# Moving small loads from GpSimd's DMA queue to ScalarE's, and reordering the start of the projection stages, in a two-model transformer kernel

## The chip, the cores and the metric

The kernel runs on one core of a Trainium2 chip. The metric is the device time of one launch in microseconds (us), the median of several runs. The engines of the core are TensorE (PE in the profile), VectorE (DVE), ScalarE (ACT), GpSimd (POOL) and SyncE (SP, which issues DMAs only). Each works through its own instruction list in order. A DMA is issued by an instruction on one of these lists, and whatever stands behind it in the same list starts after the issue.

## The reference, cut to what matters

512 tokens of width 1024 go through a first model (forgetting attention, a mixture of experts, retention, a second mixture of experts) and then through a second one (a mixer with windowed and latent attention, then a neighbourhood mixer). All is in float32. What the change touches is the start of four kinds of stage:

```python
def forgetting_attention(h, w_in, b_f, w_out):
    proj = h @ w_in
    q, k, v, gate = jnp.split(proj[..., :4 * D_MODEL], 4, axis=-1)
    f_logit = (proj[..., 4 * D_MODEL:] + b_f).astype(F32)
    cum = jnp.cumsum(jax.nn.log_sigmoid(f_logit), axis=1).transpose(0, 2, 1)
    ...
        s = s + c_b[..., :, None] - cum[..., None, :]
def retention(h, w_in, gn_gain, w_out):
    q, k, v, gate = jnp.split(proj, [H * dk, 2 * H * dk, 2 * H * dk + H * dv], axis=-1)
    q = rotary(heads(q, dk), pos)
    k = rotary(heads(k, dk), pos) * (dk ** -0.5)
    ...
def neighbourhood_latent(q, k, v, kc, vc, rpb):
        s_loc = jnp.einsum('bqhd,bkhd->bhqk', qr, kr).astype(jnp.float32) * scale + bias.astype(jnp.float32)
```

`cum` is a row per head that is added to the scores; `bias` is a table per head; `kc` and `vc` are keys and values of a context that was projected earlier in the kernel and kept in DRAM.

## The kernel before, in words

The work is a list of stages. In each stage every engine runs its own part, drains and signals; before its part it waits until all other engines have signalled the stage before (a `slack` of 1 lets an engine skip that for one other engine). Weights of 2 MB come on SP's queue into a ring of three buffers, each reloaded when its last product has been read.

**Projection stages** (`Products`) are lists of jobs. A job fills a PSUM bank by products on PE (`fill`), and then VectorE ("v") or ScalarE ("a") takes it (`take`). `needs` makes the taker wait for an earlier take, `after` makes PE wait for one, and `onto=j` lets PE add onto the bank of job j, for which PE waits until that job has been taken, as the bank's last holder.

**Sevens** computes a projection of 512 tokens by 512 columns as 2x2 blocks with seven block products instead of eight. Each product is 8 matmuls of 128x256. The sums that it needs are made by VectorE: `token_sum(1..4)` from the tokens, `weight_sums` (t1, t2, t3) from the weights. `unit` emits the products in this order: p1 (copied out by ScalarE into `P1`), p6 (needs t2), p2 (onto p1's bank, taken by ScalarE), then p7 (needs t3), p5, c21, c12. With `lead=True`, p2 comes right behind p1 and ahead of p6, and before the change it has its own bank and is taken by VectorE, which adds `P1`. `lead` is set for the first unit of the second fox stage, of retention heads 1 to 3, and of both stages of mixer c: six units.

**Fox stages** (`FoxProducts`, two, each of 8 heads): QT and KT have two extra rows for each head, ones and the cumulated decay. GpSimd sets the ones by two memsets, waits for `cum` (in the first stage) and issues 16 DMAs of one row of 2 KB each. VectorE makes `cum` through ScalarE's Exp and Ln and a scan. ScalarE has Exp and Ln first, and then its takes (`drains`), the first of which copies p1.

**Retention head 0**: token sums on VectorE first, then the products of queries (rotated by VectorE), `weight_sums`, the products of keys (rotated), and the sevens units.

**Context loads** (`FetchingProducts`: stages pa, pb0, pb1 and, as `BandProducts`, pc0 and pc1): two or three DMAs on GpSimd's queue at the start of the stage, waited for at its end.

**Neighbours** (na0, na1: attention with a bias table per head, two heads a pair, 8 units of scores a pair): tables are loaded by GpSimd (two DMAs a head, 224 KB each), GpSimd adds a window mask to them (`band`), and VectorE adds them to scores. The first four heads' tables are loaded in the projection stage ahead, the others when the first pair and the second pair are through. In each step of `Attend.act`, ScalarE copies transposed probabilities and then makes the exponential of the next unit.

**Expert stages** stream 32 x 6 MB of weights through eight buffers on SP's queue.

Of the kernel before, what the change touches and what calls it, by code (L numbers as in the profile page):

```python
# [115 lines left out]
def build(nc, io):  # L116
    ctx = ExitStack()
    with ctx:
# [505 lines left out]
        class Sevens:  # L624
# [52 lines left out]
            def unit(self, u, tokens_first, out, scale=None, func=None, then=None, lead=False):  # L677
# [33 lines left out]
                def second():  # L711
                    if not lead:
                        return p.job("a", self.fill(X(1, 0), w(1, 0), tokens_first, True), take11, units=(u,), onto=p1)
                    made = p.job("v", self.fill(X(1, 0), w(1, 0), tokens_first), taker(0, 0, self.P1), units=(u,), needs=[p1])
                    finish(0, 0, made)
                    return made
# [1619 lines left out]
        class FoxProducts(Products):  # L2336
# [16 lines left out]
            def pool(self, pool):  # L2353
                pool.memset(self.QT[64:66, :, :], 1.0).then_inc(self.ds("ones"), 1)
                pool.memset(self.KT[64:66, :, :], 1.0).then_inc(self.ds("ones"), 1)
                pool.wait_ge(self.ds("ones"), 2)
                if not self.half:
                    pool.wait_ge(self.ds("cum"), 1)
                for h in range(8):
                    g = 8 * self.half + h  # L2360
                    pool.dma_start(self.QT[64:65, h, :], self.c[g:g + 1, :]).then_inc(self.ds("laid"), 16)
                    pool.dma_start(self.KT[65:66, h, :], self.nc_[g:g + 1, :]).then_inc(self.ds("laid"), 16)
                pool.wait_ge(self.ds("laid"), 16 * 16)
# [15 lines left out]
            def act(self, act):  # L2379
                if not self.half:  # L2380
                    tmp = self.tmp[0:FOX_H]
                    act.wait_ge(self.ds("abs"), 1)
                    act.activation(tmp, tmp, ACT.Exp, scale=-1.0).then_inc(self.ds("log"), 1)
                    act.wait_ge(self.ds("log"), 1)
                    act.activation(tmp, tmp, ACT.Ln, bias=1.0).then_inc(self.ds("log"), 1)
                self.drains(act, "a")

# [16 lines left out]
        class FetchingProducts(Products):  # L2404
# [4 lines left out]
            def pool(self, pool):  # L2409
                for dst, src in self.pairs:  # L2410
                    pool.dma_start(dst, src).then_inc(self.s("fetched"), 16)
                pool.wait_ge(*self.till("fetched", 16 * len(self.pairs)))
# [196 lines left out]
        def retention():  # L2609
# [8 lines left out]
            def queries_keys(p, qk, tables, between=None):  # L2618
                for i, dst in enumerate((R_Q, R_K)):
                    if i and between:  # L2620
                        between()
# [22 lines left out]
            for h in range(RET_H):  # L2644
# [10 lines left out]
                if h == 0:  # L2655
                    loads(p, (R_ROT, io["rot"]), (R_DEC, io["decay"]))
                    sevens.begin(p)
                    for n in range(1, 5):
                        sevens.token_sum(n)
                    queries_keys(p, qk[0], (p.s("small"), p.at("small") + 32), lambda: sevens.weight_sums(uv))  # L2660
                else:
                    sevens.begin(p).weight_sums(uv)
# [311 lines left out]
        class Neighbours(Attend):  # L2974
# [4 lines left out]
            def load(self, pool, h):  # L2979
                for j0, p0 in ((1, 0), (0, GRID)):  # L2980
                    pool.dma_start(self.TT[p0:p0 + GRID, h // 2 % 2, h % 2], io["bands"][self.h0 + h, :, j0:j0 + 14, :])\
                        .then_inc(self.s(f"bias{h // 2 % 2}"), 16)

# [12 lines left out]
            def pool(self, pool):  # L2996
                for pair in range(1, self.heads // 2 - 1):
                    pool.wait_ge(self.s("max"), self.at("max") + 2 * NT * pair)
                    for h in range(2 * pair + 2, 2 * pair + 4):
                        self.load(pool, h)  # L3000
                    self.band(pool, range(2 * pair + 2, 2 * pair + 4))
# [8 lines left out]
        class BandProducts(FetchingProducts):  # L3010

            neighbours = None

            def pool(self, pool):
                for h in range(4):
                    self.neighbours.load(pool, h)
                super().pool(pool)
# [110 lines left out]
```

## Time and profile before

| | |
|---|---|
| time, median of 3 runs | 3057.36 us (3052.78 to 3061.17) |
| the profiled execution's own time | 3057.36 us |
| its span | 3055.6 us |
| busy PE / DVE / ACT / POOL | 2732.0 / 1058.9 / 639.8 / 238.6 us |
| mean granted TensorE clock | 0.960 of full |

The span runs from the first to the last instruction. A busy PE is pipelined work and no measure of how close it is to its peak. A granted clock of 1.00 is 2.4 GHz, and 0.50 is 1.2 GHz.

### The profile page before, as it was taken

What the parts mean: (1) busy time and instruction counts of PE and PEld (TensorE: products, weight loads), DVE (VectorE), ACT (ScalarE), POOL (GpSimd) and SP (SyncE); (2) the same over time, 40 slices, a digit from 0 to 9 for tenths busy, and PEclk for the clock granted to TensorE, in tenths of its full rate; (3) what the DMA queues carried; (4) which work ended last, traced back from release to release, by engine and by line L of the source; (5) the groups of instructions that cost most, each with busy time, mean ns of one, the idle gap of its engine ahead of it and who ended that gap; (6) DMA issues with size and microseconds to landing.
All of it is one profiled execution on the core that took longest, in us unless ns stands there. A gap on an engine that the chain in (4) does not pass through costs nothing.

```text
span 3055.6 us, 33942 instructions
## 1 busy us (share of the span) xinstructions
PE 2732.0 (89%) x13758; PEld 1665.3 (55%) x13758; DVE 1058.9 (35%) x2452; ACT 639.8 (21%) x1310; POOL 238.6 (8%) x234
## 2 busy tenths in 40 slices
PE   7999969999989599999969989888599999899998
PEld 6858733554444275674733444343366565775864
DVE  4344431112122333323331111110444344656566
ACT  2130421123222100000020011000333234134053
POOL 2001010000000100000010000000201010201211
PEclk9999989999999799999979999999799999999999
DMA  4913258999998521232368999998410211320310
GB/s 175 357 36 133 89 195 348 419 417 423 415 402 359 210 83 55 71 122 84 139 269 358 424 419 424 421 420 359 162 37 14 66 32 47 121 68 13 121 25 35
DMA packets 125429, 639.42 MB, mean 209 GB/s; under 512 B 10464, under 2 KB 24864, under 8 KB 100048
## 3 DMA queue, kind: packets, MB, share of 16 engines
q1 hardware_dynamic: 92928, 541.93, 44.4%
q0 software_dynamic: 15392, 54.74, 5.2%
q10 hardware_dynamic: 16944, 40.46, 3.5%
q8 instruction: 114, 1.87, 0.3%
q14 instruction: 51, 0.42, 0.0%
HBM read 588.80 MB, written 48.23 MB: 208 GB/s over the span
## 4 chain that ended last, share of the span: by engine, by line
PE 69%; DMA 16%; DVE 5%; issue 3%; ACT 2%; PEld 2%; PEldq 1%; ACTq 1%; POOL 1%; SPq 0%; DVEq 0%; POOLq 0%
PE psum L672 19%; PE psum L2024 10%; DMA ring<-in_expert_w_gu 9%; PE psum L785 7%; PE psum L2036 5%; PE psum L911 5%; PE psum L577 4%; DMA arena<-in_expert_w_gu 3%; PE psum L567 3%; PE psum L940 3%; PE psum L929 3%; PE psum L1161 1%; PE psum L2017 1%; PE psum L2626 1%; PEld psum L2626 1%
## 5 line engine op out<-in xcount | busy, mean ns | idle before, releaser
L2024 PE MATMUL psum<-ring,XT 128*64 128x512 f32 x1024 | 247.6, 624 | 21.7 <-DMA ring<-in_expert_w_gu 18.8
L2024 PE MATMUL psum<-arena,XT 128*64 128x512 f32 x1024 | 237.7, 605 | 32.4 <-DMA arena<-in_expert_w_gu 32.3
L2096 DVE TENSOR_TENSOR XT<-XT,psum 64x512 f32<-64x512 f32 x64 | 44.1, 690 | 538.5 <-ACT XT L2099 538.5
L785 PE MATMUL psum<-ring,arena 128*128 128x512 f32 x512 | 222.7, 594 | 7.4 <-DVEq L3087 5.0
L911 PE MATMUL psum<-arena 64*128 64x384 f32 (+7 forms) x736 | 192.7, 478 | 25.0 <-ACT arena L965 16.7
L672 PE MATMUL psum<-arena 128*128 128x256 f32 x768 | 173.6, 379 | 0.0
L2024 PEld LDWEIGHTS psum<-arena,XT 128*64 128x64 f32 x1024 | 76.6, 139 | 171.2 <-issue 139.1
L2024 PEld LDWEIGHTS psum<-ring,XT 128*64 128x64 f32 x1024 | 75.8, 143 | 170.6 <-issue 131.3
L785 PEld LDWEIGHTS psum<-ring,arena 128*128 128x128 f32 x512 | 96.4, 190 | 126.6 <-issue 115.5
L672 PEld LDWEIGHTS psum<-arena 128*128 128x128 f32 x768 | 146.3, 191 | 19.4
L953 ACT ACTIVATE arena<-psum 128x512 f32<-128x512 f32 (+3 forms) x304 | 133.1, 477 | 102.4 <-PE psum L929 100.7
L965 ACT ACTIVATE arena<-psum,rt 128x768 f32<-128x768 f32 (+4 forms) x192 | 143.9, 750 | 39.2 <-DVE rt L2994 22.7
L2099 ACT ACTIVATE XT<-psum 64x512 f32<-64x512 f32 x64 | 37.7, 589 | 540.1 <-PE psum L2024 540.0
L929 PE MATMUL psum<-cst,arena 128*128 128x128 f32 x880 | 137.9, 286 | 10.0 <-DVE arena L1009 5.0
L672 PE MATMUL psum<-XT,ring 128*128 128x256 f32 x576 | 130.5, 381 | 3.9 <-DVEq L3087 3.9
L672 PE MATMUL psum<-ring,XT 128*128 128x256 f32 x576 | 130.3, 380 | 2.0 <-POOLq L3087 2.0
L929 PEld LDWEIGHTS psum<-cst,arena 128*128 128x128 f32 x880 | 100.9, 144 | 56.4 <-issue 31.1
L689 ACT ACTIVATE XT<-psum 128x512 f32<-128x512 f32 x24 | 14.3, 596 | 558.5 <-PE psum L672 558.5
L911 PEld LDWEIGHTS psum<-arena 64*128 64x128 f32 (+2 forms) x736 | 87.7, 199 | 71.9 <-issue 42.2
L940 PE MATMUL psum<-arena 128*64 128x128 f32 x1760 | 118.3, 280 | 5.5 <-ACT arena L953 5.5
L672 PEld LDWEIGHTS psum<-XT,ring 128*128 128x128 f32 x576 | 109.0, 190 | 21.7 <-issue 3.8
L672 PEld LDWEIGHTS psum<-ring,XT 128*128 128x128 f32 x576 | 109.2, 190 | 19.1 <-PEq L3087 3.6
(365 smaller groups left out, 3831.7 us busy)
## 6 DMA issues: line engine op xcount, KB each, us to landing
ring<-in_expert_w_gu SPq DMA_DIRECT2D x64, 2048.0 KB, 20.5
arena<-in_expert_w_gu SPq DMA_DIRECT2D x64, 2048.0 KB, 21.6
arena<-in_expert_w_down SPq DMA_DIRECT2D x32, 2048.0 KB, 14.0
ring<-in_expert_w_down SPq DMA_DIRECT2D x32, 2048.0 KB, 13.4
ring<-in_ada_w SPq DMA_DIRECT2D x12, 2048.0 KB, 9.1
ring<-in_fox_w_in SPq DMA_DIRECT2D x8, 2048.0 KB, 12.6
XT<-xg_dram ACTq DMA_DIRECT2D x32, 512.0 KB, 10.6
y_dram<-XT ACTq DMA_DIRECT2D x128, 128.0 KB, 9.7
```

What stands on the lines that cost most here:

```text
L567: i = pe.matmul(ps[0][0:cols_[1] - cols_[0], 0:ntok], w[:, c, cols_[0]:cols_[1]], x[:, c, tok:tok + ntok], start=(c == 0), stop=(c == k - 1))
L577: i = pe.matmul(ps[0][:, 0:width], x[:, c, t * P:(t + 1) * P], w[:, c, c0:c0 + width], start=(c == 0), stop=(c == k - 1))
L672: m = pe.matmul(ps[0][:, 2 * P * i:2 * P * (i + 1)], x, w, start=(not onto and i == 0 and c == 0), stop=(c == 3), skip_group_check=True)
L785: i = pe.matmul(bank(self.bank0 + n % 4), self.x[:, c, t * P:(t + 1) * P], w[:, c, half * BANK:(half + 1) * BANK], start=(c == 0), stop=(c ...
L911: ins = pe.matmul(self.s_at(n, c0, c1), lhsT, rhs, start=True, stop=True)
L929: i = pe.transpose(bank(b)[:, j * P:(j + 1) * P], self.P[:, u % 4, (k0 + j) * P:(k0 + j + 1) * P], ident)
L940: ins = pe.matmul(psum[hh * DH:(hh + 1) * DH, (6 + pair % 2) * BANK + i * P:(6 + pair % 2) * BANK + (i + 1) * P], v(h + hh, kt), self.PT[: ...
L953: act.activation(self.PT[:, m % 2, u % 2, k0:k0 + k, :], bank(b)[:, 0:k * P].rearrange("p (k q) -> p k q", k=k), ACT.Copy)\
L965: act.activation(self.P[:, n % 4, 0:hi - lo], self.s_at(n, lo, hi), ACT.Exp, bias=sm[:, 0, n:n + 1], accum_out=sm[:, 1, n:n + 1]).then_inc ...
L2024: i = pe.matmul(psum[side * BR:(side + 1) * BR, 0:FF], x[:, 4 * part + c, :], w[:, c, side * FF:(side + 1) * FF], start=(part == 0 and c = ...
L2036: i = pe.matmul(psum[half * BR:(half + 1) * BR, 5 * BANK:6 * BANK], self.HT[:, c, :], w[:, c, half * BANK:(half + 1) * BANK], start=(c == ...
L2626: m = pe.matmul(ps[b], wv[:, c, b * P:(b + 1) * P], XT[:, c, 0:SEQ], start=(c == 0), stop=(c == KC - 1))
```

## The change

Five edits. (1) In a leading unit, p2 is added onto p1's bank and taken by ScalarE, as in the other units, but still stands ahead of p6. (2) The 16 row DMAs of each fox stage move from GpSimd to ScalarE, ahead of all of ScalarE's takes. (3) The context loads move to ScalarE, ahead of its takes. (4) In retention head 0, token sums and weight sums all come behind the two rotations. (5) The bias tables are loaded by ScalarE: the first four heads' ahead of its takes in the projection stage, the others ahead of an exponential in the attention; GpSimd keeps the mask additions.

```diff
                 def second():
-                    if not lead:
-                        return p.job("a", self.fill(X(1, 0), w(1, 0), tokens_first, True), take11, units=(u,), onto=p1)
-                    made = p.job("v", self.fill(X(1, 0), w(1, 0), tokens_first), taker(0, 0, self.P1), units=(u,), needs=[p1])
-                    finish(0, 0, made)
-                    return made
+                    return p.job("a", self.fill(X(1, 0), w(1, 0), tokens_first, True), take11, units=(u,), onto=p1)
...
             def pool(self, pool):
                 pool.memset(self.QT[64:66, :, :], 1.0).then_inc(self.ds("ones"), 1)
                 pool.memset(self.KT[64:66, :, :], 1.0).then_inc(self.ds("ones"), 1)
-                pool.wait_ge(self.ds("ones"), 2)
-                if not self.half:
-                    pool.wait_ge(self.ds("cum"), 1)
-                for h in range(8):
-                    g = 8 * self.half + h
-                    pool.dma_start(self.QT[64:65, h, :], self.c[g:g + 1, :]).then_inc(self.ds("laid"), 16)
-                    pool.dma_start(self.KT[65:66, h, :], self.nc_[g:g + 1, :]).then_inc(self.ds("laid"), 16)
-                pool.wait_ge(self.ds("laid"), 16 * 16)
...
                     act.activation(tmp, tmp, ACT.Ln, bias=1.0).then_inc(self.ds("log"), 1)
+                    act.wait_ge(self.ds("cum"), 1)
+                act.wait_ge(self.ds("ones"), 2)
+                for h in range(8):
+                    g = 8 * self.half + h
+                    act.dma_start(self.QT[64:65, h, :], self.c[g:g + 1, :]).then_inc(self.ds("laid"), 16)
+                    act.dma_start(self.KT[65:66, h, :], self.nc_[g:g + 1, :]).then_inc(self.ds("laid"), 16)
                 self.drains(act, "a")
+                act.wait_ge(self.ds("laid"), 16 * 16)
...
-            def pool(self, pool):
+            def act(self, act):
                 for dst, src in self.pairs:
-                    pool.dma_start(dst, src).then_inc(self.s("fetched"), 16)
-                pool.wait_ge(*self.till("fetched", 16 * len(self.pairs)))
+                    act.dma_start(dst, src).then_inc(self.s("fetched"), 16)
+                super().act(act)
+                act.wait_ge(*self.till("fetched", 16 * len(self.pairs)))
...
                 if h == 0:
                     loads(p, (R_ROT, io["rot"]), (R_DEC, io["decay"]))
-                    sevens.begin(p)
-                    for n in range(1, 5):
-                        sevens.token_sum(n)
-                    queries_keys(p, qk[0], (p.s("small"), p.at("small") + 32), lambda: sevens.weight_sums(uv))
-                else:
-                    sevens.begin(p).weight_sums(uv)
+                    queries_keys(p, qk[0], (p.s("small"), p.at("small") + 32))
+                sevens.begin(p).weight_sums(uv, tokens=(h == 0))
...
+            def before_exp(self, act, n):
+                pair, r = divmod(n, 2 * NT)
+                if r == 0 and 1 <= pair < self.heads // 2 - 1:
+
+                    act.wait_ge(self.s("max"), self.at("max") + n)
+                    for h in range(2 * pair + 2, 2 * pair + 4):
+                        self.load(act, h)
...
             def pool(self, pool):
-                for pair in range(1, self.heads // 2 - 1):
-                    pool.wait_ge(self.s("max"), self.at("max") + 2 * NT * pair)
-                    for h in range(2 * pair + 2, 2 * pair + 4):
-                        self.load(pool, h)
-                    self.band(pool, range(2 * pair + 2, 2 * pair + 4))
+                self.band(pool, range(4, self.heads))
...
+            def act(self, act):
+                for h in range(4):
+                    self.neighbours.load(act, h)
+                super().act(act)
+
             def pool(self, pool):
-                for h in range(4):
-                    self.neighbours.load(pool, h)
-                super().pool(pool)
                 self.neighbours.band(pool, range(4))
```

## Rows read from the trace of the kernel before

**Rows 1.** The page's chain that ended last, by engine; the chain's first fox piece.

```profile
PE 69%; DMA 16%; DVE 5%; issue 3%; ACT 2%; PEld 2%; PEldq 1%; ACTq 1%; POOL 1%; SPq 0%; DVEq 0%; POOLq 0%
...
31.97 24.40 PE psum L672 x112
```

**Rows 2.** Timeline, first fox stage: start us, us, engine, line, operation, [idle before].

```profile
38.21 0.57 ACT L689 ACTIVATE XT<-psum 128x512 f32<-128x512 f32 x1
...
38.91 3.65 PE L672 MATMUL psum<-XT,ring 128*128 128x256 f32 x16
...
40.94 0.41 DVE L2376 TENSOR_SCALAR arena<-arena 16x512 f32<-16x512 f32 x1
...
41.96 0.49 POOL L2361 DMA_DIRECT2D arena<-arena  x1 [10.10 <-DVE arena L2376]
```

**Rows 3.** DMA issues by line: duration ns min/median/max; the last from the timeline.

```profile
L2132 ACTq DMA_DIRECT2D XT<-xg_dram x32: 321/326/456, 457.1 to 2056.2; - x32
...
L2103 ACTq DMA_DIRECT2D y_dram<-XT x128: 452/566/1330, 488.4 to 2131.3; - x128
...
L1914 ACTq DMA_DIRECT2D context_k_c<-arena x1: 1630/1630/1630, 2132.0 to 2132.0; - x1
...
1.66 0.45 ACTq L274 DMA_DIRECT2D sinkb<-in_vectors  x1
```

**Rows 4.** Timeline, second fox stage.

```profile
222.53 7.15 PE L672 MATMUL psum<-XT,ring 128*128 128x256 f32 x32 [1.01 <-DVEq L3087]
...
225.95 3.50 POOL L2355 MEMSET arena<- 2x4096 f32 x1
...
229.75 0.48 POOL L2361 DMA_DIRECT2D arena<-arena  x1 [0.30 <-POOL arena L2355]
```

**Rows 5.** Windows: us, busy of PE, PEld, DVE, ACT, POOL, granted clock, DMA share, GB/s.

```profile
2602.20:2606.60 4.40, 0.00 (x0) 0.00 (x0) 2.79 (x4) 2.21 (x4) 1.53 (x2) 0.99 0.74 251
2606.80:2610.50 3.70, 0.00 (x0) 0.00 (x0) 3.17 (x15) 1.31 (x2) 0.00 (x0) 0.50 0.65 247
2610.60:2613.10 2.50, 2.50 (x12) 2.50 (x13) 0.07 (x1) 0.78 (x1) 0.00 (x0) 0.50 0.03 7
...
1044.70:1049.90 5.20, 5.20 (x25) 5.20 (x26) 2.63 (x10) 2.10 (x3) 0.00 (x0) 0.50 1.07 375
```

**Rows 6.** Token sums by line, then the timeline of retention head 0.

```profile
L645 DVE TENSOR_TENSOR arena<-XT x8: 1218/1222/1226, 24.9 to 2623.3; 128x1024 f32<-128x1024 f32 x8
...
1080.12 0.69 DVE L2634 TENSOR_TENSOR arena<-psum,arena 128x512 f32<-128x512 f32 x1 [6.32 <-PE psum L2626]
...
1083.24 0.68 DVE L2639 TENSOR_TENSOR arena<-arena 128x512 f32<-128x512 f32 x1
1083.37 3.62 PE L672 MATMUL psum<-arena 128*128 128x256 f32 x16
```

**Rows 7.** Timeline, retention head 1: a leading unit.

```profile
1201.46 7.15 PE L672 MATMUL psum<-ring,XT 128*128 128x256 f32 x32 [0.98 <-POOLq L3087]
...
1205.28 0.60 ACT L689 ACTIVATE XT<-psum 128x512 f32<-128x512 f32 x1 [45.98 <-PE psum L672]
```

**Rows 8.** Timeline: one row of stage pb0, then the start of stage pc0.

```profile
2417.57 0.59 ACT L2959 ACTIVATE arena<-psum 96x512 f32<-96x512 f32 x1 [6.50 <-PE psum L587]
...
2617.52 7.15 PE L672 MATMUL psum<-XT,ring 128*128 128x256 f32 x32 [1.93 <-DVEq L3087]
...
2621.34 0.60 ACT L689 ACTIVATE XT<-psum 128x512 f32<-128x512 f32 x1 [4.45 <-PE psum L672]
```

**Rows 9.** Timeline, attention na0.

```profile
2734.55 0.90 ACT L965 ACTIVATE arena<-psum,rt 128x768 f32<-128x768 f32 x1 [0.35 <-DVE rt L2994]
...
2735.14 2.10 POOL L2981 DMA_DIRECT2D arena<-in_bands  x4 [95.42 <-DVE rt L2994]
...
2736.40 0.92 PE L911 MATMUL psum<-arena 64*128 64x384 f32 x4
```

**Rows 10.** SP's queue: the last first filling of an expert buffer, and the first refill.

```profile
433.14 0.43 SPq L1999 DMA_DIRECT2D arena<-in_expert_w_gu  x1
...
470.48 0.33 SPq L1999 DMA_DIRECT2D ring<-in_expert_w_down  x1
```

**Rows 11.** GpSimd's row DMAs by line.

```profile
L2361 POOL DMA_DIRECT2D arena<-arena x16: 484/484/488, 42.0 to 236.4; - x16
```

More of the change, by code:

```diff
@@ L2616, in qk_unit, with queries_keys @@
                 return Weights.add((0, KC, 256, w[:, 256 * h:256 * (h + 1)]), (2048, KC, 256, w[:, D + 256 * h:D + 256 * (h + 1)]))
-            def queries_keys(p, qk, tables, between=None):
+            def queries_keys(p, qk, tables):
                 for i, dst in enumerate((R_Q, R_K)):
-                    if i and between:
-                        between()
                     def fill(pe, ps, i=i):
@@ L2977, in build, with load @@
             TT = region(22528, 2, 2, 14, GRID)
-            def load(self, pool, h):
+            def load(self, act, h):
                 for j0, p0 in ((1, 0), (0, GRID)):
-                    pool.dma_start(self.TT[p0:p0 + GRID, h // 2 % 2, h % 2], io["bands"][self.h0 + h, :, j0:j0 + 14, :])\
+                    act.dma_start(self.TT[p0:p0 + GRID, h // 2 % 2, h % 2], io["bands"][self.h0 + h, :, j0:j0 + 14, :])\
                         .then_inc(self.s(f"bias{h // 2 % 2}"), 16)
+            def before_exp(self, act, n):
[4 more added lines that the diff above has]
+                        self.load(act, h)
             def maximum(self, dve, n):
```

## The prediction, made before the result was known

> **What bounds the kernel now.** I read the page's chain first. TensorE carries most of it, and DMA, that is the expert weights, is the only other large share; GpSimd has 1%, and its DMA queue none [rows 1]. So little can be won by relieving GpSimd. Next I read the timeline at each place that the diff touches, since five small edits have five local limits. In the first fox stage TensorE runs 112 matmul records without a break [rows 1], and nothing in that stage waits for weights: whatever holds it at the start of such a stage is not made up later. What is to be seen in each stretch is therefore whether TensorE stands, and for whom. GpSimd's DMA issues lie beside that work. ScalarE's list, by contrast, has the copy of p1 at its front, for which TensorE waits with p2.
>
> **Price of an issue on ScalarE.** The trace has such issues, but none of a single row and none of these tables. Loads took 0.321 to 0.456 us, small ones at the start 0.45, stores to DRAM 0.566 in the median, and one store of 1 MB in many pieces 1.63 [rows 3]. I take x = 0.45 (the small one is the nearest), with 0.33 and 0.57 as ends. GpSimd needs 0.484 [rows 11].
>
> **A. First fox stage.** Now ScalarE copies p1 at 38.21, and p2 starts at 38.91, 0.70 later; nearly no stall, as p6 lies between. VectorE ends `cum` at 40.94 + 0.41 = 41.35 [rows 2]. After the change ScalarE waits for that, issues 16 rows (16 x 0.45 = 7.2) and only then copies p1: p2 starts at 41.35 + 0.15 (a semaphore; half of the 0.30 in [rows 4]) + 7.2 + 0.7 = 49.4, which is 10.5 later. Behind ScalarE's wait stand all its takes; VectorE's take of p6 needs p1's and is held as well. With x at its ends: 8.6 and 12.4.
>
> **B. Second fox stage.** p1 and p2 run back to back from 222.53 for 7.15, so p2 starts at about 222.53 + 3.45 = 225.98. GpSimd's second memset ends at 225.95 + 3.50 = 229.45 [rows 4]. ScalarE then issues for 7.2 and copies: 229.6 + 7.2 + 0.7 = 237.5, a stall of 11.5 (9.6 to 13.4). Here two edits multiply: with the old leading unit TensorE would go on with p2 and p6, 6.9 us of products, while the copy is late.
>
> **Clock.** Such stalls cost more than their length. After 4.6 us with no product the granted clock went from 1.00 to 0.50, and when products came back it stayed at 0.50 for 2.5 us in one place and over 5.2 us in another [rows 5]. At half rate that loses 1.25 to 2.6 us. I take 2 for A and for B each.
>
> **C. Retention head 0.** VectorE's sums lie under the query and key products today, and p6 starts at 1083.37, straight after p1. After the change the order on VectorE is rotation of queries, rotation of keys (1080.12 to 1083.24 + 0.68 = 1083.92), then token sum 1, t1, token sum 2, t2: four of 1.22, about 1.2 apart [rows 6], so 1088.7. p6 waits 5.35. The later two sums and t3 are ready before p7. The clock may fall at the very end of that: 1 (0 to 2.6). Sum 6.4.
>
> **D. Leading units of heads 1 to 3.** p1 ends at 1201.46 + 3.45 = 1204.91, the copy runs 1205.28 to 1205.88 [rows 7], p2 could start at about 1205.95: 1.05 each, 3.1 for three. VectorE is spared a take and ScalarE gets one; neither is late in these stages, so that is worth 0.
>
> **E. Stages pc0 and pc1.** ScalarE issues 8 tables and 3 context loads ahead of the p1 copy: 11 x 0.45 = 5.0. p1 ends at 2617.52 + 3.45 = 2620.97, and the copy ran at 2621.34 [rows 8]; now p2 starts at 2617.6 + 5.0 + 0.7 = 2623.3, a stall of 2.3, for two stages 4.6. At x = 0.33 only D's 1.05 is left, 2.1; if the three context loads, which are made of many pieces, each cost 1.63 and the tables 0.57, it is 6.8 each, 13.6.
>
> **F. Attention na0 and na1.** Four times ScalarE issues 4 tables ahead of an exponential, 1.8 us. An exponential ends at 2734.55 + 0.90, with its accumulator's reading about 2735.6, and the scores that need its bank start at 2736.40 [rows 9]: 0.8 of slack. So 4 x 1.0 = 4 (2 at x = 0.33; 9.1 at x = 0.57 with no slack). The loads go out when they do now, and the masks are added by the same GpSimd instructions.
>
> **Costs of nothing.** In pa, pb0 and pb1 two or three issues (up to 1.4 us) go into ScalarE's idle time before its first take; the tightest is 6.50 us [rows 8]. The waits for `laid` and `fetched` move to ScalarE's end, long after the data lands. Earlier tables in the projection stages meet a GpSimd that has been idle for 95.42 us before its next load [rows 9], so nothing waits for them.
>
> **A rule against this sum.** The row shows GpSimd's issues at 484 ns, minimum and median, beside a busy VectorE [rows 11]. The Trainium skill, "DMA: Bandwidth & Descriptors", section "Issuing engine by pattern", says that plain loads belong on the Sync or Scalar path, which it calls generally faster. By the row alone nothing here waits for a landing, and the sum is A to F; by the rule the loads land sooner, which is worth 0 to the same sum unless landings or GpSimd's descriptor work are on the path, the second rival below.
>
> **Sum.** A 10.5 + 2, B 11.5 + 2, C 6.4, D 3.1, E 4.6, F 4 = 44.1. The profiled execution took 3057.36, which is the median too: 3101.5. Low ends: 8.6 + 1.25 + 9.6 + 1.25 + 5.35 + 3.1 + 2.1 + 2 = 33.2, so 3090.6. High ends: 12.4 + 2.6 + 13.4 + 2.6 + 7.95 + 3.1 + 13.6 + 9.1 = 64.8, so 3122.
>
> **Rivals.**
> - *The expert stages swallow it* (no change). They are bound by weights, so a delay ahead of them could vanish in a wait for a transfer. Then A to D (35.5) cost nothing and E and F give 3066. It needs a weight stream that goes on while TensorE is late. Against it: all eight buffers are filled by 433.14, and the first refill goes out only at 470.48, after a first use [rows 10]; the fillings too wait for stages that are themselves late. Chance 0.04.
> - *GpSimd's DMA work was hurting VectorE* (not slower). The 32 row issues, 32 tables and 11 context loads at about 0.5 us are 38 us of GpSimd. If VectorE stood still through all of it and TensorE behind it, 38 come back, and with the low ends the time is 3090.6 - 38 = 3053. It decides only from about 33 us of real standstill. Against it: eight token sums took 1218 to 1226 ns, some of them beside these issues [rows 6]. Chance 0.04.
> - *An issue is nearly free on ScalarE.* With x = 0.05, A is 4.1, B 5.1 and 1 for the clock, C 6.4, D 3.1, E 2.1, F 0: 21.8, 3079. Against it: no issue in these rows is under 0.321 [rows 3]. Chance 0.05.
> - *ScalarE's queue backs up.* If it can't take 11 or 16 loads in a row and each holds ScalarE as long as the store of 1.63 [rows 3] did, A and B grow by 16 x 1.18 = 19 each and E by 13 a stage, hence 3165; half of it 3133. For it: that row; against it: a single row has few pieces. Chance 0.07.
>
> **How the numbers follow.** The forecast has 0.80 and gives 3101. The range takes its bounds, widened a little at the low end towards the cheap issue: 3084 to 3122. A difference under 0.3% (9 us) can't be told from none here. All cases but the first two rivals are slower: 0.92. The two share 0.08: 0.05 within 0.3%, 0.03 faster.
>
> **What would show it.** In the changed profile: ScalarE's copy of p1 near 49 and near 237 us plus the shift so far, behind 16 issues, and TensorE idle for about 10.5 and 11.5 us there with a clock of 0.50 after; a gap of 5.3 us ahead of p6 in head 0, ended by VectorE's L659; three gaps of 1.05; gaps of 2.3 in pc0 and pc1; the same expert stages, only later. Wrong if an issue of a row costs under 0.3 or over 0.6 us, if the DVE instructions of these stages get shorter, or if a later stage of the changed kernel is shorter than before.

## The result, and the profile after

| | before | after |
|---|---|---|
| median, 4 runs each | 3055.07 us (3051.34 to 3061.17) | 3106.51 us (3103.49 to 3109.66) |
| the profiled execution's own time | 3057.36 us | 3102.76 us |
| busy PE / DVE / ACT / POOL | 2732.0 / 1058.9 / 639.8 / 238.6 us | 2736.0 / 1047.4 / 647.6 / 196.9 us |
| mean granted TensorE clock | 0.960 | 0.955 |

The ratio is 1.0167 [1.0144, 1.0188]: the change costs 51.4 us. The forecast was 3101.5 in a range of 3084 to 3122, slower. The two profiled executions lie 45.4 apart, since that of before was 2.3 above its median and that of after 3.7 below (45.4 + 2.3 + 3.7 = 51.4). The traces are set against each other on the 45.4. The median of before rests on four executions here; in 48 later ones, beside the experiments, it was 3051. Against that, 3106.51 would be 55 above. The kernel after was not run again beside those, so the 51.4 has to be read with its interval, 44 to 57.

The view that sums TensorE's waits by what ended them shows most of it in two lines (us in total, times, longest). The trace of before has neither line, and its other waits are those of after within 1.5 us.

```profile
PE psum L672 <- ACT XT L689: 38.4, 7, 14.2
PE psum L672 <- DVE arena L659: 5.0, 1, 5.0
```

L689 is ScalarE's copy of p1, and L659 VectorE's sum for p6. Eight stalls, 43.4 us; GpSimd's 42 us less of work bought nothing that the time shows. Now each in its place; the timelines have start, duration, engine, line, operation and, in brackets, the idle time before with its releaser. Rows between those shown are left out.

**First fox stage (A)**, to be held against [rows 2]:

```profile
40.92 0.41 DVE L2364 TENSOR_SCALAR arena<-arena 16x512 f32<-16x512 f32 x1
41.37 0.64 ACTq L2378 DMA_DIRECT2D arena<-arena  x1
...
51.00 0.61 ACTq L2379 DMA_DIRECT2D arena<-arena  x1
51.66 0.60 ACT L689 ACTIVATE XT<-psum 128x512 f32<-128x512 f32 x1 [13.37 <-issue]
52.31 5.75 PE L672 MATMUL psum<-XT,ring 128*128 128x256 f32 x16 [13.25 <-ACT XT L689]
```

The sum of VectorE is ready at the same time as before. Then 16 issues, 0.64 apart, and only then the copy of p1: p2 starts at 52.31 instead of 38.91. It takes 5.75 instead of 3.65, the half clock. Stall and clock are 13.25 + 2.1 = 15.4.

**Second fox stage (B)**, against [rows 4]:

```profile
235.50 3.69 PE L672 MATMUL psum<-XT,ring 128*128 128x256 f32 x16 [0.98 <-DVEq L3083]
238.96 3.51 POOL L2351 MEMSET arena<- 2x4096 f32 x1
...
242.57 0.53 ACTq L2378 DMA_DIRECT2D arena<-arena  x1
...
252.75 0.60 ACT L689 ACTIVATE XT<-psum 128x512 f32<-128x512 f32 x1 [48.07 <-issue]
253.40 5.90 PE L672 MATMUL psum<-XT,ring 128*128 128x256 f32 x16 [14.20 <-ACT XT L689]
```

p1 alone runs ahead of the stall, not p1 and p2: the leading unit waits for its copy now. 14.2 + 2.3 = 16.5.

**Retention head 0 (C)**, against [rows 6]: p6 waits for VectorE's L659, 5.0, and then takes 5.88 instead of 3.62. Sum 7.3.

```profile
1112.32 1.22 DVE L659 TENSOR_TENSOR arena<-ring,arena 128x1024 f32<-128x1024 f32 x1
...
1113.60 5.88 PE L672 MATMUL psum<-arena 128*128 128x256 f32 x16 [5.00 <-DVE arena L659]
```

**Retention head 1 (D)**, against [rows 7]: the copy stands 3.81 behind the start of p1 as before, but now p2 follows it. TensorE idles 0.77 and starts p2 1.0 later than p1's end would allow; heads 2 and 3 are the same, 3.0 in all.

```profile
1233.95 3.69 PE L672 MATMUL psum<-ring,XT 128*128 128x256 f32 x16 [0.98 <-POOLq L3083]
1237.76 0.60 ACT L689 ACTIVATE XT<-psum 128x512 f32<-128x512 f32 x1 [45.98 <-PE psum L672]
```

**Stages pc0 and pc1 (E)**, against [rows 8]; the last two rows are pc1's.

```profile
2649.33 5.07 ACTq L2971 DMA_DIRECT2D arena<-in_bands  x8
...
2654.43 1.32 ACTq L2406 DMA_DIRECT2D arena<-context_k_c  x2
...
2656.46 0.60 ACT L689 ACTIVATE XT<-psum 128x512 f32<-128x512 f32 x1 [7.70 <-issue]
...
2657.11 5.41 PE L672 MATMUL psum<-XT,ring 128*128 128x256 f32 x16 [4.05 <-ACT XT L689]
...
2877.54 6.25 PE L672 MATMUL psum<-XT,ring 128*128 128x256 f32 x16 [4.57 <-ACT XT L689]
```

Eleven issues last 7.1 us, p2 waits 4.05 and 4.57, and half clock costs 1.8 and 2.6 (5.41 and 6.25 for what takes 3.62). Sum 13.0.

**Attention na0 (F)**, against [rows 9]:

```profile
2774.29 0.52 ACTq L2971 DMA_DIRECT2D arena<-in_bands  x1
...
2774.84 1.91 ACTq L2971 DMA_DIRECT2D arena<-in_bands  x3
...
2776.85 0.90 ACT L961 ACTIVATE arena<-psum,rt 128x768 f32<-128x768 f32 x1 [1.85 <-PE psum L925]
...
2777.90 0.92 PE L907 MATMUL psum<-arena 64*128 64x384 f32 x4 [0.54 <-ACT arena L961]
```

The exponential comes later by about the four issues, and the scores that need its bank wait 0.54. From its first matmul to the first one behind it, na0 lasts 84.98 where it lasted 84.73, and na1 85.04 where it lasted 85.08. F is 0, within 0.3.

**What came back.** 15.4 + 16.5 + 7.3 + 3.0 + 13.0 = 55.2, and the traces differ by 45.4. Other stages were shorter than before, the fox attentions most of all. Their first scores and the first matmul of the stage behind them, before and then after:

```profile
136.88 0.46 PE L911 MATMUL psum<-arena 66*128 66x128 f32 x2 [1.42 <-ACTq L3087]
...
193.82 6.68 PE L785 MATMUL psum<-ring,arena 128*128 128x512 f32 x15 [0.99 <-ACTq L3087]
...
327.45 0.46 PE L911 MATMUL psum<-arena 66*128 66x128 f32 x2 [1.42 <-ACTq L3087]
...
386.40 8.82 PE L1161 MATMUL psum<-ring,arena 128*128 128x512 f32 x20 [0.99 <-DVEq L3087]
```

```profile
152.38 0.46 PE L907 MATMUL psum<-arena 66*128 66x128 f32 x2 [1.42 <-ACTq L3083]
...
206.82 7.54 PE L781 MATMUL psum<-ring,arena 128*128 128x512 f32 x17 [0.99 <-POOLq L3083]
...
357.07 0.46 PE L907 MATMUL psum<-arena 66*128 66x128 f32 x2 [1.42 <-ACTq L3083]
...
411.51 8.82 PE L1157 MATMUL psum<-ring,arena 128*128 128x512 f32 x20 [0.99 <-DVEq L3083]
```

Before, they last 56.94 and 58.95; after, 54.44 and 54.44. That is 7.0 of the 9.8. Another 4.5 lie in the attentions behind stages pb0 and pb1, 52.94 and 52.73 before and 49.96 and 51.26 after; they are 50.0 to 52.9 in the other traces, with no clear order by edits. Smaller differences of both signs make up the rest. For the first fox attention the windows show where the time went (us, busy of PE, PEld, DVE, ACT and POOL, granted clock, DMA share, GB/s): before, TensorE is busy for 92% of 18 us at full clock, and in the attention's first microseconds the clock falls. The window of after has it at 1.00 in the same work.

```profile
120.00:138.00 18.00, 16.58 (x82) 14.49 (x81) 4.36 (x7) 2.49 (x4) 0.00 (x0) 1.00 1.02 396
138.00:145.00 7.00, 6.43 (x23) 4.35 (x23) 3.61 (x13) 4.34 (x14) 0.00 (x0) 0.55 1.00 355
```

```profile
152.00:162.00 10.00, 8.53 (x51) 6.11 (x53) 6.12 (x20) 6.82 (x21) 0.00 (x0) 1.00 1.01 352
```

The same two stretches, measured between the same instructions in the traces of the experiments below, take 54.4 to 61.2 us. They are not simply noise. In the five kernels that have the long stall in the first fox stage (the kernel after, edit 2 alone, edits 1 and 2, half of the rows, loads behind two copies), the first attention took 54.4 every time. In the seven that have no such stall it took 54.4 to 59.4, and 54.4 only once. (The second is 58.95 before and 54.4 in all others of these.) The kernel with the rows behind all copies stands apart, as its attentions follow a wait of their own. So part of the time that came back may be an effect of the stall itself. Each kernel has one trace, and no experiment separates the two, so this is not shown.

### The profile page after: what moved, and what is told of

It reads as the page before. It is cut to its first block, busy times and chain, and to the rows that moved or that the text cites. A ratio compares the mean times of both kernels' runs of the same rounds, so it can differ in the third digit from the quotient of the medians.

```text
span 3101.0 us, 33935 instructions
## 1 busy us (share of the span) xinstructions
PE 2736.0 (88%) x13758; PEld 1663.5 (54%) x13758; DVE 1047.4 (34%) x2439; ACT 647.6 (21%) x1323; POOL 196.9 (6%) x157
## 4 chain that ended last, share of the span: by engine, by line
PE 68%; DMA 15%; DVE 5%; issue 3%; ACT 2%; ACTq 2%; PEld 2%; PEldq 1%; POOL 1%; SPq 0%; POOLq 0%; DVEq 0%
PE psum L672 19%; PE psum L2020 10%; DMA arena<-in_expert_w_gu 8%; PE psum L781 7%; PE psum L2032 5%; PE psum L907 5%; DMA ring<-in_expert_w_gu 5%; PE psum L577 4%; PE psum L567 3%; PE psum L925 3%; PE psum L936 3%; PE psum L1157 1%; PE psum L2620 1%; PEld psum L2620 1%; PE psum L2013 1%
## 5 line engine op out<-in xcount | busy, mean ns | idle before, releaser
L2092 DVE TENSOR_TENSOR XT<-XT,psum 64x512 f32<-64x512 f32 x64 | 44.1, 690 | 540.1 <-ACT XT L2095 540.1
L907 PE MATMUL psum<-arena 64*128 64x384 f32 (+7 forms) x736 | 184.6, 465 | 25.0 <-ACT arena L961 16.6
L672 PE MATMUL psum<-XT,ring 128*128 128x256 f32 x576 | 139.8, 399 | 39.5 <-ACT XT L689 36.1
L961 ACT ACTIVATE arena<-psum,rt 128x768 f32<-128x768 f32 (+4 forms) x192 | 144.0, 750 | 38.4 <-DVE rt L2992 16.4
L672 PEld LDWEIGHTS psum<-XT,ring 128*128 128x128 f32 x576 | 114.5, 201 | 61.2 <-ACT XT L689 37.7
L925 PE MATMUL psum<-cst,arena 128*128 128x128 f32 x880 | 135.8, 283 | 10.5 <-DVE arena L1005 5.4
L689 ACT ACTIVATE XT<-psum 128x512 f32<-128x512 f32 x24 | 14.3, 597 | 567.9 <-PE psum L672 467.2
```

The costliest lines, as they stand in the source:

```text
L672: m = pe.matmul(ps[0][:, 2 * P * i:2 * P * (i + 1)], x, w, start=(not onto and i == 0 and c == 0), stop=(c == 3), skip_group_check=True)
L907: ins = pe.matmul(self.s_at(n, c0, c1), lhsT, rhs, start=True, stop=True)
L925: i = pe.transpose(bank(b)[:, j * P:(j + 1) * P], self.P[:, u % 4, (k0 + j) * P:(k0 + j + 1) * P], ident)
L961: act.activation(self.P[:, n % 4, 0:hi - lo], self.s_at(n, lo, hi), ACT.Exp, bias=sm[:, 0, n:n + 1], accum_out=sm[:, 1, n:n + 1]).then_inc ...
```

## Experiments

The kernel before ran beside each group of experiments; "above before" is the ratio's excess times its median there (3050.97 for the edits made alone; 3050.79 for rows behind the third copy, rows on GpSimd and every transfer in a gap; 3052.34 for the rest). The times differ by a few us from one execution to the next, which is as much as some of the effects. The stages that the edits touch repeat far better, so each trace is also read by stage, from the first matmul of a stage to the first one of the next (us):

| kernel | fox 1 | fox 2 | head 0 | pc0 | pc1 |
|---|---|---|---|---|---|
| before | 111.94 | 104.92 | 77.58 | 98.46 | 98.46 |
| edit 2 alone | 127.78 | 112.48 | 77.58 | 98.46 | 98.46 |
| edit 1 alone | 111.94 | 105.96 | 77.58 | 99.49 | 99.49 |
| edits 3 and 5 alone | 111.94 | 104.92 | 77.58 | 98.46 | 98.46 |
| edit 4 alone | 111.94 | 104.92 | 85.62 | 98.46 | 98.46 |
| edits 1 and 2 | 126.98 | 121.33 | 77.58 | 99.49 | 99.49 |
| after (all) | 127.46 | 121.57 | 85.00 | 104.46 | 105.82 |
| after, rows behind all copies | 127.18 | 119.94 | 85.89 | 104.46 | 105.86 |
| after, rows behind the third copy | 111.94 | 105.96 | 84.24 | 104.44 | 105.87 |
| after, rows on GpSimd | 111.94 | 105.96 | 85.57 | 104.44 | 105.47 |
| after, half of the rows | 121.86 | 117.04 | 85.75 | 104.44 | 105.92 |
| after, loads behind two copies | 126.94 | 121.30 | 85.79 | 99.50 | 99.49 |
| every transfer in a gap | 111.94 | 104.92 | 77.58 | 98.46 | 98.46 |

A stage holds its stall and its half clock together. Heads 1 to 3 add 1.03 us each wherever edit 1 is in. By stages the whole change costs 15.5 + 16.7 + 7.4 + 3.1 + 6.0 + 7.4 = 56.1.

### Each edit alone, on the kernel before

**Edit 2, the row DMAs on ScalarE.**

```diff
-                pool.wait_ge(self.ds("ones"), 2)
...
-                    pool.dma_start(self.QT[64:65, h, :], self.c[g:g + 1, :]).then_inc(self.ds("laid"), 16)
...
+                act.wait_ge(self.ds("ones"), 2)
+                for h in range(8):
+                    g = 8 * self.half + h
+                    act.dma_start(self.QT[64:65, h, :], self.c[g:g + 1, :]).then_inc(self.ds("laid"), 16)
...
                 self.drains(act, "a")
```

> The kernel before with edit 2 alone: the 16 row DMAs of each fox stage issued by ScalarE ahead of its takes; the leading unit keeps its own bank for p2. My theory (TensorE waits for whatever stands ahead of the p1 copy on ScalarE, 0.64 us an issue as measured in the changed kernel): the first stage stands 13.3 us plus 1.9 of half clock, as in the changed kernel; in the second p1, p2 and p6 cover 6.9 us of the late copy, so it stands 14.3 - 6.9 = 7 to 8 us or less. Sum 22 to 25 us slower. Rival (each edit costs its own amount, independent of the leading unit): both stages as in the changed kernel less the 1.05 of the leading unit, 30 us.

Measured: 3073.25, ratio 1.0072 [1.0054, 1.009], 22 us above before. In the first fox stage p2 stands as in the changed kernel. In the second it stands less, and less than the 7 to 8 that I had expected, as the timeline of this kernel shows:

```profile
237.63 7.14 PE L672 MATMUL psum<-XT,ring 128*128 128x256 f32 x32 [0.98 <-DVEq L3086]
...
244.61 3.62 PE L672 MATMUL psum<-arena 128*128 128x256 f32 x16
...
254.88 0.60 ACT L689 ACTIVATE XT<-psum 128x512 f32<-128x512 f32 x1 [49.77 <-issue]
...
259.57 6.58 PE L672 MATMUL psum<-XT,ring 128*128 128x256 f32 x16 [4.43 <-DVE XT L686]
```

With the old leading unit, TensorE has p2 and three further pieces to do while ScalarE issues, and it stands 4.4 instead of 14.2. I had counted only two pieces as cover.

**Edit 1, the leading units.**

```diff
-                    if not lead:
-                        return p.job("a", self.fill(X(1, 0), w(1, 0), tokens_first, True), take11, units=(u,), onto=p1)
...
-                    finish(0, 0, made)
-                    return made
+                    return p.job("a", self.fill(X(1, 0), w(1, 0), tokens_first, True), take11, units=(u,), onto=p1)
```

> The kernel before with edit 1 alone: p2 of the six leading units on p1's bank. Theory: six stalls of one ScalarE copy, 1.05 us each, 6.3 us slower (0.2%), and no granted clock lower than before, as the stalls are short. Rival (VectorE relieved of six takes lets sums come earlier): no change or faster.

Measured: 3056.76, ratio 1.0016 [1.0006, 1.0026], 5 us above before: the six gaps are there, 4.6 us of idle TensorE in all, 0.77 each. The three touched stages in the table are 1.03 longer each, so six make 6.2, as expected.

**Edits 3 and 5, the loads.**

```diff
-                for h in range(4):
-                    self.neighbours.load(pool, h)
...
+            def act(self, act):
+                for h in range(4):
+                    self.neighbours.load(act, h)
+                super().act(act)
...
```

> The kernel before with edits 3 and 5: context loads and bias tables on ScalarE's queue; leading units keep their own bank. Theory: the p1 copy is as late as in the changed kernel (5 us behind p1), but p2 and p6 cover 6.9 us of that, so pc0 and pc1 lose 0 to 1 us, pa, pb0 and pb1 nothing, the attentions na0 and na1 nothing (as in the changed kernel's trace): same time within 2 us. Rival (issues on ScalarE cost the stage by themselves, by the queue or by transfers that collide): 6 us a stage as in the changed kernel, 12 slower.

Measured: 3052.43, ratio 1.0011 [1.0001, 1.0021], 3 us above before. The 11 issues hold ScalarE just as long as in the changed kernel, but TensorE has p1, p2 and p6 in hand: its timeline in pc0 has no gap, and both stages last as long as before.

```profile
2611.92 7.14 PE L672 MATMUL psum<-XT,ring 128*128 128x256 f32 x32 [1.93 <-DVEq L3094]
...
2618.30 0.64 ACTq L2411 DMA_DIRECT2D arena<-context_v_c  x1
...
2618.90 3.62 PE L672 MATMUL psum<-arena 128*128 128x256 f32 x16
2618.99 0.60 ACT L689 ACTIVATE XT<-psum 128x512 f32<-128x512 f32 x1 [7.70 <-issue]
```

**Edit 4, the order in head 0.**

```diff
-                    sevens.begin(p)
-                    for n in range(1, 5):
-                        sevens.token_sum(n)
-                    queries_keys(p, qk[0], (p.s("small"), p.at("small") + 32), lambda: sevens.weight_sums(uv))
...
+                    queries_keys(p, qk[0], (p.s("small"), p.at("small") + 32))
+                sevens.begin(p).weight_sums(uv, tokens=(h == 0))
```

> The kernel before with edit 4 alone: token sums and weight sums of retention head 0 behind both rotations. Theory: p6 of that stage waits 5.0 us for t2 and TensorE then runs at half clock for some us, 7 in all, 0.2% slower. Rival (the sums are ready anyway, or the delay is swallowed by the later wait for GpSimd in the retention stage): under 2 us.

Measured: 3059.7, ratio 1.0028 [1.0018, 1.0038], 9 us above before; p6 waits 4.99 and then takes 6.51, and the stage is 8.0 longer.

The four add up to 0.72 + 0.16 + 0.11 + 0.28 = 1.27%, 39 us. The whole change costs 1.67%, 51. The difference, 12 us, has an uncertainty of about 10, so the times alone barely show it. The stages do: edit 1 adds 1.0 to a stage alone, but 7.8 more than that to fox 2 beside edit 2, and 5.0 and 6.3 more to pc0 and pc1 beside edits 3 and 5. So the difference is what edit 1 does to edits 2, 3 and 5.

### Edits 1 and 2 together

> The kernel before with edits 1 and 2 together (leading units copied by ScalarE; row DMAs issued by ScalarE ahead of its copies). Alone they cost 22.3 and 5.8 us. Theory (they multiply in the second fox stage: with the old leading unit TensorE has 7 us of products during the issues and stands 4.4 us, with the new one it stands 14.3 plus about 2 of half clock): 37 us above the kernel before (34 to 40). Rival (they add): 28 us.

Measured: 3085.84, ratio 1.0107 [1.009, 1.0123], 33 us above before (27 to 38). By the times both theories stay possible. The trace decides for the product: p2 of the second fox stage waits 14.20 for the copy, where edit 2 alone had 4.43, and the stage is 16.4 longer than before, where the two edits alone make it 7.6 and 1.0 longer. With the other stages that is 36.6 in all, the 37 expected.

### Rows behind all of ScalarE's copies

```diff
+                self.drains(act, "a")
+                if not self.half:
                     act.wait_ge(self.ds("cum"), 1)
                 act.wait_ge(self.ds("ones"), 2)
...
-                self.drains(act, "a")
                 act.wait_ge(self.ds("laid"), 16 * 16)
```

> The kernel after, with ScalarE issuing the same 16 row DMAs in each fox stage, but behind all its copies of products instead of ahead of the first. Theory (the place ahead of the copy of p1 costs, the queue does not): the stall of the first fox stage goes (13.3 us and 1.9 of half clock), in the second only the leading unit's gap of 1.05 is left of 14.3 and 2.2; the changed kernel's 51 us come down by 29 to 31, so about 20 to 23 us above the kernel before. Rival (the queue or the landing of the rows costs as well, because the fox attention waits for rows that leave later): less than 20 of it comes back, and TensorE or GpSimd stands at the start of the attention after the projections.

Measured: 3116.23, ratio 1.0204 [1.0187, 1.0221], 62 us above before. My expectation failed; this is slower than the change itself. The stalls ahead of p2 are gone, and this stands at the end of the first fox stage:

```profile
135.91 0.63 ACT L707 ACTIVATE arena<-arena 128x512 f32<-128x512 f32 x1 [2.82 <-DVE arena L685]
135.97 0.64 ACTq L2380 DMA_DIRECT2D arena<-arena  x1
...
146.29 0.61 ACTq L2381 DMA_DIRECT2D arena<-arena  x1
...
151.91 0.77 PE L907 MATMUL psum<-arena 66*128 66x128 f32 x2 [16.65 <-ACTq L3084]
```

The last activation of the list is also the last work of the stage. With the issues behind it, the attention waits 16.65 and in the second stage 15.40, where it waited 1.42 before, and then both attentions took 61.2 us instead of 54.4; the clock is 0.50 in the first 16 us of both. I had taken the tail of the list to be free because GpSimd's rows land so early. It is as tight as its head.

### Rows behind the third copy

```diff
+                lead = [i for i, j in enumerate(self.jobs) if j["eng"] == "a"][2] + 1
+                self.drains(act, "a", 0, lead)
+                if not self.half:
...
-                self.drains(act, "a")
+                self.drains(act, "a", lead)
```

> The kernel after, with the 16 row issues of each fox stage on ScalarE behind its third copy of products, where it has stood idle for 18 us or more until its next copy, and the issues take 10.3. Theory (an issue costs by what ScalarE owes next: ahead of the first copy 13 us of stall each, behind the last copy the whole 16.7 at the start of the attention, in this gap nothing): no stall ahead of p2 beyond the leading unit's 1.05 in the second fox stage, none at the start of the attention; 25 to 31 us less than the kernel after, some 20 to 26 above the kernel before. Rival (rows issued by ScalarE cost through the queue or the landing wherever they stand): 10 us or more of it remains against the same kernel with the rows issued by GpSimd.

Measured: 3074.62, ratio 1.0086 [1.006, 1.0112], 26 us above before, 25 less than the change. TensorE's waits for L689 fell from 38.4 to 11.7, which is the 38.4 less 13.25 and 14.2, and the leading unit's 0.77 more. One thing is not as I wrote it: the two 64-row activations are one take, so the issues came behind the copy at 61.93 and not into the 18 us ahead of it.

```profile
61.93 0.60 ACT L689 ACTIVATE XT<-psum 128x512 f32<-128x512 f32 x1 [18.15 <-PE psum L672]
61.99 0.64 ACTq L2381 DMA_DIRECT2D arena<-arena  x1
...
71.62 0.61 ACTq L2382 DMA_DIRECT2D arena<-arena  x1
72.09 3.62 PE L672 MATMUL psum<-arena 128*128 128x256 f32 x16
72.28 1.20 ACT L693 ACTIVATE arena<-psum 64x512 f32<-64x512 f32 x2 [9.76 <-PE psum L672]
```

The copy at L693 comes at 72.28 instead of 68.85, 3.4 late, and TensorE doesn't stop: the stage lasts 111.94, as before. So it is not ScalarE's lateness that costs, but whether TensorE has other pieces until then.

### Rows back on GpSimd, the rest of the change kept

> The kernel after with edit 2 undone: the 32 row DMAs are issued by GpSimd again, all other edits stay. Theory: the same as the kernel with the rows in ScalarE's gap, within 2 us; 20 to 26 us above the kernel before (edits 1, 3, 4 and 5: 5.8 and 8.7 measured alone, 13.3 read for stages pc0 and pc1 less what their clock gives back). Rival (ScalarE's queue costs by itself): 10 us or more less than with the rows in the gap.

Measured: 3078.02, ratio 1.009 [1.0066, 1.0115], 27 us above before. The two times are 3.4 apart, well inside their intervals, and both fox stages last exactly as long as with the rows on ScalarE behind the third copy (111.94 and 105.96). The queue that carries them is worth nothing either way. The Trainium skill, "DMA: Bandwidth & Descriptors", section "Rules for kernel authors", has it that spreading transfers over the issuing engines saves the issue time of a sequencer and adds no bandwidth. These two runs agree as far as they go: where the issue time is covered, the choice of engine changed nothing.

### Half of the rows

```diff
                     act.dma_start(self.QT[64:65, h, :], self.c[g:g + 1, :]).then_inc(self.ds("laid"), 16)
-                    act.dma_start(self.KT[65:66, h, :], self.nc_[g:g + 1, :]).then_inc(self.ds("laid"), 16)
...
+                    pool.dma_start(self.KT[65:66, h, :], self.nc_[g:g + 1, :]).then_inc(self.ds("laidk"), 16)
```

> The kernel after, with only 8 of the 16 row DMAs of each fox stage on ScalarE ahead of its copies; the other 8 are issued by GpSimd as in the kernel before. Theory (each issue is paid for singly, 0.64 us, and the wait for VectorE's sum or GpSimd's memset is paid once): the stalls are 13.3 - 5.1 = 8.2 and 14.3 - 5.1 = 9.2 us, half clock behind them as before, so 10.2 us less than the kernel after, about 41 above the kernel before. Rival (the wait itself, or a shorter stall that keeps the clock up, decides): the stalls differ from 8.2 and 9.2 by more than 1, or no half clock follows and 14 come back.

```profile
41.57 5.12 ACTq L2385 DMA_DIRECT2D arena<-arena  x8
...
47.39 5.26 PE L672 MATMUL psum<-XT,ring 128*128 128x256 f32 x16 [8.14 <-ACT XT L689]
...
242.87 6.49 PE L672 MATMUL psum<-XT,ring 128*128 128x256 f32 x16 [9.08 <-ACT XT L689]
```

Stalls of 8.14 and 9.08, forecast 8.2 and 9.2, and the half clock behind them stays: each issue is paid for singly. The time is 3098.44, ratio 1.0152 [1.0135, 1.0169], 46 above before and by the ratios only 5 less than the change, not 10; the difference is within the two intervals, and the times settle nothing here. By the table the two stages are 5.6 and 4.5 shorter, 10.1 together.

### Loads of pc0 and pc1 behind two copies

```diff
+                lead = [i for i, j in enumerate(self.jobs) if j["eng"] == "a"][1] + 1
+                self.drains(act, "a", 0, lead)
                 for h in range(4):
                     self.neighbours.load(act, h)
...
+                self.drains(act, "a", lead)
```

> The kernel after, with the 8 table issues and 3 context issues of stages pc0 and pc1 behind ScalarE's first two copies of products instead of ahead. Theory (issues of 0.64 ahead of the p1 copy, over its idle time, plus half clock, 13.3 us in the two stages): only the gap of the leading unit is left, 1.05 each, so 11 us less than the kernel after, about 40 above the kernel before. Rival (tables landing later are late for the masks of the neighbourhood attention, or the issues now hold later copies): under 5 us less than the kernel after.

Measured: 3097.27, ratio 1.0148 [1.0131, 1.0165], 45 us above before. TensorE's waits for L689 are 31.3 instead of 38.4, which are the 4.05 and 4.57 less two gaps of 0.77; nothing waits later. The time fell by 6 where I expected 11; again the intervals reach to it, and the trace is what shows the theory right: pc0 and pc1 are 5.0 and 6.3 shorter, 11.3 together.

### Every transfer on ScalarE, none where it is owed

Edits 2, 3 and 5 with the issues behind the first or third copy, edits 1 and 4 left out.

> The kernel before with edits 2, 3 and 5 (every transfer on ScalarE), each group of issues put where ScalarE is idle: rows behind the third copy in the first fox stage and behind the first in the second, tables and context loads of pc0 and pc1 behind the first copy; edits 1 and 4 are left out. Theory: nothing is late, the same time as the kernel before, within 2 us (edits 3 and 5 alone gave +1.5). Rival (GpSimd's DMA work was hurting VectorE): faster than the kernel before by more than 5 us. Rival (queue or landing on ScalarE costs): slower by more than 5.

Measured: 3053.72, ratio 1.0012 [1.0, 1.0024], 4 us above before (0 to 7), where I expected at most 2; the interval reaches to it. All of the transfers are issued by ScalarE, as in the change, and all five stages of the table last as long as before. Of the change's 51 us, 47 are gone; some 14 of those are edits 1 and 4, which cost 5 and 9 alone. None of GpSimd's relief shows as a gain. No experiment pointed to a version faster than the kernel before.

## Why the prediction came out as it did

- **What binds, and the sign**: right. TensorE stands for ScalarE's copy of p1 and for VectorE's sum, in each place that was named, and for nothing else that is new. Where an edit's place is undone in the changed kernel (rows, loads) its stalls go, and each edit made alone shows its own.
- **The price of an issue (x), in A, B and E**: mis-sized. I took 0.45, with ends at 0.33 and 0.57; it is 0.61 long and 0.64 from one to the next, outside my bounds. Of the rows that I had, the store to DRAM at 0.566 came nearest, not the small load at 0.45. By my own sign (wrong if a row costs over 0.6) the price failed. A's stall came out at 13.25 instead of 10.5, B's at 14.2 instead of 11.5, both from 16 x 0.19 = 3.0.
- **The clock**: 2 each for A and B held (2.1 and 2.3). For C I took 1 and it was 2.3. For E I counted none; it was 4.4.
- **C**: the wait was 5.0 (5.35 forecast), the term 7.3 instead of 6.4.
- **D**: 3.0 (3.1).
- **E**: the step that missed most, 13.0 instead of 4.6. Twice 11 x 0.19 is 4.2 and the clock 4.4. With a slack ahead of the stall, an error in x isn't scaled but falls whole on what is left. That 13.0 is still under the high end of 13.6 is luck: that end rests on context loads at 1.63 each, and they took 0.64.
- **F**: missed, 0 instead of 4. The issues did delay the exponential, but I took the bank's 0.8 for all the slack there was; the scores wait 0.54 and the next ones are back in step.
- **The multiplication of two edits in B**: right in the prediction, and edit 2 alone shows it (4.43 against 14.2). I did not say that E has the same one; edits 3 and 5 alone leave pc0 and pc1 as they were, where the changed kernel has 13.0 there.
- **Later stages**: I had named it a sign of being wrong if a later stage of the changed kernel is shorter than before. The fox attentions are, by 2.5 and 4.5 us, and so are those behind pb0 and pb1. I had no term for that. It does not touch the stalls, but the sum of the stalls is not the whole difference. VectorE's instructions beside the mask additions moved too, some shorter and some longer; the last section has one.
- **The sum**: 44.1 forecast, 55.2 by the stalls of the trace, 51.4 by the medians. The mechanism was right and the sum too small by a fifth. The misses are of both signs: A, B, C and E were too low by 15.2 in all, F too high by 4. That the profiled 3102.76 lies so close to 3101.5 is luck: the shorter attentions, 7 us in the fox attentions alone, hid most of what the working missed.

The rivals: the expert stages swallowed nothing (in the changed kernel they are as long as before, within 0.5 us each). GpSimd's DMA work hurt nobody. The kernel with every transfer in a gap shows that, and so does the trace of before: 14 of VectorE's two-input operations of 128x1024 ran beside GpSimd's DMA issues, and took 1.22 us in the mean, as elsewhere. Nearly free issues are out. A queue that backs up is out too, for as many issues as stand in a row here: the sixteenth takes 0.61 as the second does.

**Still open**: why the clock falls at the start of the first fox attention in some kernels and not in those with a long stall some 100 us ahead. It does not explain the two experiments whose times fell short of their stalls (half of the rows, loads behind two copies): their fox attentions took 54.4, as in the kernel after. Their touched stages gained all that was expected; the difference lies in stages that no edit touches and in the four executions of before that the 51.4 rests on. The medians themselves, 3098.44 and 3097.27, are 8 and 9 below 3106.51, where 10 and 11 were expected.

## What to carry to other kernels

A DMA issue on an engine's own list is work of that engine, and its price is set by what that engine owes next and by whether the consumer has other pieces meanwhile; the same 16 issues cost 15 to 17 us ahead of the first copy and nothing in the middle of the stage. Behind the last copy they cost 14 to 15 us, and an attention that followed at half clock took 7 more. Two harmless edits can multiply when one takes away the work that covers the other: look for the cover of each in the code as it will be. Where a wait is only partly covered, an error in the price falls whole on what is left, so work that case out at both ends of the price, and add the clock.

## What the hardware showed

Durations of the row issues on ScalarE, from the view by line (ns, minimum, median, maximum):

```profile
L2378 ACTq DMA_DIRECT2D arena<-arena x16: 529/611/644, 41.4 to 251.4; - x16
```

GpSimd needed 484 for the same rows [rows 11], so moving them to ScalarE made the issue dearer, by a quarter. They also landed no sooner, 1.7 us from issue against GpSimd's 1.5; the tables took 4.6 against 4.5. The Trainium skill, "DMA: Bandwidth & Descriptors", section "Latency and other measured facts", puts the first byte at about 600 ns for ScalarE's kind of issue and about 1 us for GpSimd's; in these rows the end of the transfer shows no such lead. An issue does run beside an activation in progress: that at 61.99 begins 0.06 behind the copy at 61.93 and neither is longer for it.

What does slow VectorE is GpSimd's arithmetic. In the changed kernel the tables' mask additions come 6.5 us into pc0 instead of 14, and one of VectorE's token sums beside them takes 3.10 instead of 1.22:

```profile
2655.94 9.40 POOL L3001 TENSOR_TENSOR arena<-arena,cst 128x896 f32<-128x896 f32 x4 [20.85 <-DMA arena<-in_bands]
2656.24 3.10 DVE L645 TENSOR_TENSOR arena<-XT,arena 128x1024 f32<-128x1024 f32 x1
```

In all 13 traces every two-input VectorE operation of this shape that took over 1.4 us ran beside a two-input operation of GpSimd's (three or four in the two kernels compared here). TensorE waited for none of them.
